# Latent attention: the content and the rotated part of a head stacked into one 128-row tile

## The chip, the cores and the metric

The kernel runs on one core of a Trainium2 chip. The metric is the time of one execution in microseconds (us) on the device; a run is an execution, and the median of the runs stands for a kernel. The engines of the core are TensorE (PE in the rows, with PEld for its weight loads), VectorE (DVE), ScalarE (ACT), GpSimd (POOL) and SyncE (SP, which only issues transfers here). Each runs its own program in order, and they wait for each other on semaphores.

## The reference

The reference runs two model blocks on 512 tokens of width 1024, the second with two layers. The change is in the first mixer of those two layers, latent attention with 8 heads. Queries and keys of a head have two parts: a content part of 64 numbers and a rotated part (rotary position) of 32 numbers; the rotated key is the same for all heads.

```python
q = (rmsnorm(c_q, g) @ mla_w_uq[l]).reshape(B, S, 8, 64 + 32)
kv = (rmsnorm(c_kv, g) @ mla_w_ukv[l]).reshape(B, S, 8, 64 + 64)
k_rot = broadcast_to(apply_rope(k_pe, cos_m, sin_m), (B, S, 8, 32))
q_a = concatenate([q[..., :64], apply_rope(q[..., 64:], cos_m, sin_m)], -1)
k_a = concatenate([kv[..., :64], k_rot], -1)
y_a = causal_softmax_attention(q_a, k_a, kv[..., 64:], 96 ** -0.5)
```

The attention works on blocks of 128 queries; block i sees the first 128(i+1) keys. The dot product over 96 numbers is the sum of the product over the 64 content numbers and the product over the 32 rotated ones.

## The kernel before

Activations lie transposed: channels on the 128 partitions, tokens along the free axis. A dense product (`lin`, L897) runs over the whole array in three passes of split weights; its weights come by DMA, ACT writes their high halves (`whi`, L1858), DVE their low halves (`wlo`, L2953), chunk by chunk in the order of `weight_plan`.

Latent attention runs over 16 items n = 4j+i per layer (`MLA_ITEMS`): j is one of four pairs of heads, i one of four query blocks, so the width of the scores is w = 128(i+1), that is 128, 256, 384 or 512. The two heads of a pair lie in the two halves of one tile: `QN` and `KN` hold the content parts (rows 0 to 63 the first head, 64 to 127 the second), double-buffered over j. `QR[g]` holds the rotated queries of four heads, 32 rows each, and `KR` the rotated key four times over. For an item PE makes four products in plain float32, two heads of content (L1563, 64 rows each) and two heads of the rotated part (L1566, 32 rows each), that add up in one PSUM bank per head.

The order of the loop is written by hand in each engine's program. In turn n PE does `m_scores(n)`, `m_turn(n-2)` (transposes of the weights, L1574), `m_values(n-3)` (L1585), and at i=1 the key product of the next pair (`m_keys`, bank 7), at i=2 its query product (`m_queries`, bank 7 again). DVE does in turn n: the low part of the pair's output at n-4 (`yal`, L3751, which frees bank 6 for PE's next `m_values`), `m_scores(n)` (mask and minimum out of PSUM, L3735), `m_weights(n-1)` (reciprocal and scaling of `mp`, L3741 and L3745), and at i=1 `m_keys(j+1)`: a `wlo`, then the copy of the keys out of bank 7 (`kn`, L3727). ACT does in turn n: `yah` (L2601), `m_turn(n-2)` (`mpt`, L2595), `m_weights(n)` (exponential, L2588), `whi` for later chunks, and at i=2 the copy of the next pair's queries (`qn`, L2578).

A rotation is a product with a permutation on PE (L1508), times sine on DVE into `TMP` (`tm`, L3641), times cosine in place on POOL (L4177), and a sum on DVE: L3715 for the key, L3722 for each group of four heads. The second group's rotation stands in turn n=1. `("as", l, n)` names the end of the scores of item n, `("ap", l, n, b)` the scaled weights, `("aT", ...)` the transposed ones.

PE's score step is

```python
q.wait_ge(("mqn", l, j), ("mkn", l, j), ("mq", l, j // 2), ("kr", l))
for b in range(2):
    r = slice(64 * b, 64 * b + 64)
    e.matmul(ps[b][:, 0:w], QN[j % 2][r, own], KN[j % 2][r, 0:w], start=True, stop=False, skip_group_check=True)
for b in range(2):
    r = slice(64 * (j % 2) + 32 * b, 64 * (j % 2) + 32 * b + 32)
    m = e.matmul(ps[b][:, 0:w], QR[j // 2][r, own], KR[r, 0:w], start=False, stop=True, skip_group_check=True)
```

Of the kernel before, what the change touches and what calls it, by code (L numbers as in the profile page):

```python
# [110 lines left out]
def weight_plan():  # L111
# [8 lines left out]
    def S(name, idx, k0, kt, cols, banks, halves=2):  # L120
        i = raw_only(name, idx, k0, kt, cols, banks)
        units.append((i, halves, ("raw", i, 0, kt * plan[i][5])))
# [142 lines left out]
    for l in range(2):  # L265
# [4 lines left out]
        moving("w_in_2", (l,), D, IN_OFF[5], 512, (0, 1, 2, 3))  # L270

        def rope_queries(g):
            S("mla_w_uq_2", (l,), 0, 3, [("c", 96 * h + 64, 32) for h in range(4 * g, 4 * g + 4)], (7 - g,))

        def pair(j):
            S("mla_w_ukv_2", (l,), 0, 2, [("c", 128 * h, 64) for h in (2 * j, 2 * j + 1)], (7 if j else 5,))
# [137 lines left out]
def build(nc, A, out):  # L414
# [288 lines left out]
    CL = at("cl", [128, 5, TL], F32R, oX0 + 26 * KB)  # L703
    C = Buf(CH, CL)
    VM = at("vm", [128, 4, 512], F32, W)
    KR = at("kr", [128, TL], F32, W + 8 * KB)[:, :]
    QN = ring("qn", 2, W + 10 * KB)
    KN = ring("kn", 2, W + 14 * KB)
    QR = ring("qr", 2, W + 18 * KB)
    TMP = ring("tm", 2, W + 22 * KB)  # L710
    MP = ring("mp", 6, W + 26 * KB)
    MMASK = at("mmask", [128, TL], F32, W + 38 * KB)[:, :]
    MPT = ring("mpt", 4, oX0 + 36 * KB)
# [144 lines left out]
    def fence(name):  # L858
        return [(name, n) for n in ("pe", "act", "dve", "pool")]
# [3 lines left out]
    def pe_program(q):  # L863
# [646 lines left out]
        for l in range(2):  # L1510
# [33 lines left out]
            def m_rope(g):  # L1544
                lin("mla_w_uq_2", C, cr, ONE, ((3, 0),))
                yield
                rotate(4 if g == 0 else 6, ("mq", l, g), PM, QR[g], ("mraw", l, g))

            def m_queries():
                lin("mla_w_uq_2", C, cr, ONE, ((3, 0),))  # L1550
# [4 lines left out]
            def m_scores(n):  # L1555

                j, i = MLA_ITEMS[n]
                own, w = slice(128 * i, 128 * i + 128), 128 * (i + 1)
                ps = [bank(2 * (n % 2) + b, ("am", l, n, b)) for b in range(2)]
                q.wait_ge(("mqn", l, j), ("mkn", l, j), ("mq", l, j // 2), ("kr", l))  # L1560
                for b in range(2):
                    r = slice(64 * b, 64 * b + 64)
                    e.matmul(ps[b][:, 0:w], QN[j % 2][r, own], KN[j % 2][r, 0:w], start=True, stop=False, skip_group_check=True)  # L1563
                for b in range(2):
                    r = slice(64 * (j % 2) + 32 * b, 64 * (j % 2) + 32 * b + 32)
                    m = e.matmul(ps[b][:, 0:w], QR[j // 2][r, own], KR[r, 0:w], start=False, stop=True, skip_group_check=True)  # L1566
                m.then_inc(q.did("as", l, n))

            def m_turn(n):
# [276 lines left out]
    def act_program(q):  # L1846
# [682 lines left out]
        for l in range(2):  # L2529
# [45 lines left out]
            def m_queries(j):  # L2575
                i = chunk("mla_w_uq_2")
                q.wait_ge(("mm", i), *(f2 if j < 2 else [("as", l, 4 * j - 5)]))
                e.activation(QN[j % 2], PS[7], ACT.Copy, scale=96.0 ** -0.5).then_inc(q.did("ev", i, 0))  # L2578
                q.note("mqn", l, j)

            def m_weights(n):
# [360 lines left out]
    def dve_program(q):  # L2942
# [706 lines left out]
        for l in range(2):  # L3649
# [61 lines left out]
                    b_low(2 * g - 1)  # L3711
            b_low(6)
            rotate(6, ("kr", l), KR, COSM, SINM, TMP[1], *f2)
            q.wait_ge(("rot0", "kr", l), ("rotc", "kr", l))
            e.tensor_tensor(KR, KR, TMP[1], ALU.add).then_inc(q.did("kr", l))  # L3715

            def m_rope(g):
                chunk("mla_w_uq_2")
                yield
                rotate(4 if g == 0 else 6, ("mq", l, g), QR[g], COSM, SINM, TMP[0], *(f2 if g == 0 else [("mq", l, 0)]))  # L3720
                q.wait_ge(("rot0", "mq", l, g), ("rotc", "mq", l, g))
                e.tensor_tensor(QR[g], QR[g], TMP[0], ALU.add).then_inc(q.did("mq", l, g))  # L3722

            def m_keys(j):
                i = chunk("mla_w_ukv_2")
                q.wait_ge(("mm", i), *(f2 if j < 2 else [("as", l, 4 * j - 5)]))
                e.tensor_copy(KN[j % 2], PS[plan[i][6][0]]).then_inc(q.did("ev", i, 0))  # L3727
                q.note("mkn", l, j)

            def m_scores(n):  # L3730
# [24 lines left out]
            next(rope)  # L3755
            chunk("mla_w_ukv_2")
            next(rope, None)
            m_keys(0)
            chunk("mla_w_uq_2")
            rope = m_rope(1)  # L3760
            next(rope)
            for n in range(16 + 4):
                if n >= 4:
                    m_values(n - 4)
                if n < 16:
                    m_scores(n)
                if 0 <= n - 1 < 16:
                    m_weights(n - 1)
                if n in (16, 17):
                    chunk("w_in_2")  # L3770
                j, i = divmod(n, 4)
                if n == 1:
                    next(rope, None)
                if j < 3 and i == 1:
                    m_keys(j + 1)
                if j < 3 and i == 2:
                    chunk("mla_w_uq_2")
                if n == 1:
                    b_low(7)
                if n == 2:  # L3780
                    b_rest(7)
# [298 lines left out]
    def pool_program(q):  # L4080
# [98 lines left out]
        for l in range(2):  # L4179
# [2 lines left out]
            square_sums(f"q{l}", 2)  # L4182
            q.note(f"end_latent{l}", "pool")
            q.wait_ge(*fence(f"end_latent{l}"), ("c2",))
            e.memset(MMASK[:, 0:384], 0.0).then_inc(q.did("mmask0", l))
            e.tensor_copy(MMASK[:, 384:512], CAUSAL).then_inc(q.did("mmask", l))
            rotate(("kr", l), KR, COSM)
            for g in range(2):
                rotate(("mq", l, g), QR[g], COSM)
            q.note(f"end_mla{l}", "pool")  # L4190
            q.note(f"end_sb{l}", "pool")
            for j in range(4):
# [355 lines left out]
```

## Time and profile before

| | |
|---|---|
| median of 3 runs | 3602.13 us (3602.01 to 3602.97) |
| span of the profiled execution | 3601.9 us |
| PE busy | 3528.8 us, 98% of the span |
| DVE, ACT, POOL busy | 60%, 45%, 17% |
| granted TensorE clock, mean | 0.995 |

The profiled execution's span runs from its first to its last instruction and is 0.2 us below the median of the runs. The latent attention of the first layer lies from about 1799 to 1870 us in the span, that of the second from about 2725 to 2796 us. A row of the timeline gives start, time from first start to last end, engine, line, operation, output<-inputs, the shape and the count of merged instructions, and in brackets how long the engine sat idle before it and which instruction ended that. A float32 product leaves two records, so "x4" behind L1563 is two products.

### The profile page before, as it was taken

The page shows a single profiled execution, that of the slowest core. Times are in us where ns is not written, and L with a number is a line of the kernel's source. Part 1 is how long each engine was busy: PE and PEld are TensorE (multiplying, and loading weights), DVE is VectorE, ACT ScalarE, POOL GpSimd, SP SyncE. Part 2 cuts the span into 40 slices and gives each one's busy share as a digit, 9 for nine tenths or more (in the row PEclk, how much of TensorE's full clock was granted, in tenths as well). Part 3 has the DMA queues.
Part 4 walks back from the last instruction along what each step waited for, and adds up shares of the span by engine and source line. Part 5 has one row for each costly group of instructions (what it writes and reads, how often), then busy time and mean ns, then how long its engine had stood idle before and what let it go on. Part 6 is the DMA issues. An engine that isn't in the chain of part 4 may idle for free.

```text
span 3601.9 us, 48925 instructions
## 1 busy us (share of the span) xinstructions
PE 3528.8 (98%) x19524; PEld 3022.3 (84%) x19524; DVE 2178.0 (60%) x3405; ACT 1637.7 (45%) x2902; POOL 621.5 (17%) x457
## 2 busy tenths in 40 slices
PE   8999999999999999999999999999999999999999
PEld 6898889999989777888767778889986777888998
DVE  4838797666665465445656443677756554348775
ACT  4246545444452563233457332444445744245444
POOL 0100043222210000000100001444410000125442
PEclk8999999999999999999999999999999999999999
DMA  7610332222234232233211323232221132332322
GB/s 264 204 43 1 117 124 65 71 71 71 62 148 163 71 119 83 92 102 98 83 53 54 104 87 98 95 104 96 101 93 55 47 100 82 97 116 86 104 99 77
DMA packets 127524, 342.06 MB, mean 95 GB/s; under 512 B 12992, under 2 KB 45632, under 8 KB 126784
## 3 DMA queue, kind: packets, MB, share of 16 engines
q1 hardware_dynamic: 118800, 306.42, 25.8%
q10 hardware_dynamic: 8496, 32.51, 2.6%
q8 instruction: 154, 2.52, 0.3%
q14 instruction: 74, 0.61, 0.1%
HBM read 330.49 MB, written 2.10 MB: 92 GB/s over the span
## 4 chain that ended last, share of the span: by engine, by line
PE 81%; DVE 7%; ACT 3%; issue 1%; POOL 1%; DVEq 0%; ACTq 0%; POOLq 0%
PE ps L897 34%; PE ps L1281 15%; PE ps L1800 10%; PE ps L1333 5%; PE ps L952 5%; PE ps L933 2%; PE ps L1645 1%; DVE wlo L2953 1%; PE ps L1456 1%; PE ps L1444 1%; PE ps L1435 1%; DVE prod L3027 1%; PE ps L1165 1%; PE ps L1138 1%; ACT whi L1858 1%
## 5 line engine op out<-in xcount | busy, mean ns | idle before, releaser
L2953 DVE TENSOR_TENSOR wlo<-raw,whi 128x1024 fp32r<-128x1024 f32 (+3 forms) x583 | 634.2, 1094 | 513.0 <-ACT whi L1858 512.9
L1858 ACT ACTIVATE whi<-raw 128x1024 fp32r<-128x1024 f32 (+3 forms) x583 | 498.3, 857 | 625.3 <-PE ps L897 182.7
L897 PE MATMUL ps<-bh,whi 128*128 128x512 f32 x768 | 307.0, 400 | 0.0
L897 PE MATMUL ps<-bh,wlo 128*128 128x512 f32 x768 | 299.2, 390 | 0.5 <-DVE wlo L2953 0.5
L897 PE MATMUL ps<-bl,whi 128*128 128x512 f32 x768 | 299.2, 390 | 0.0
L897 PE MATMUL ps<-ah,wlo 128*128 128x384 f32 (+1 forms) x768 | 247.1, 362 | 1.2 <-DVE wlo L2953 1.2
L897 PE MATMUL ps<-ah,whi 128*128 128x384 f32 (+1 forms) x768 | 247.6, 363 | 0.0
L897 PE MATMUL ps<-al,whi 128*128 128x384 f32 (+1 forms) x768 | 246.8, 362 | 0.0
L4092 POOL TENSOR_TENSOR sq<-sq,sq 128x512 f32<-128x512 f32 x50 | 75.9, 1518 | 809.4 <-ACT sq L1913 809.3
L1800 PE MATMUL ps<-uh,whi 128*128 128x512 f32 x504 | 196.2, 389 | 0.0
L1800 PE MATMUL ps<-ul,whi 128*128 128x512 f32 x504 | 196.2, 389 | 0.0
L1800 PE MATMUL ps<-uh,wlo 128*128 128x512 f32 x504 | 196.1, 389 | 0.0
L897 PEld LDWEIGHTS ps<-bh,whi 128*128 128x128 f32 x768 | 144.2, 188 | 38.3 <-issue 7.8
L897 PEld LDWEIGHTS ps<-bh,wlo 128*128 128x128 f32 x768 | 144.2, 188 | 31.5 <-DVE wlo L2953 1.0
L897 PEld LDWEIGHTS ps<-bl,whi 128*128 128x128 f32 x768 | 144.3, 188 | 31.0 <-issue 2.4
L897 PEld LDWEIGHTS ps<-ah,wlo 128*128 128x128 f32 x768 | 141.4, 188 | 16.6 <-DVE wlo L2953 1.5
L897 PEld LDWEIGHTS ps<-ah,whi 128*128 128x128 f32 x768 | 141.6, 188 | 15.3
L897 PEld LDWEIGHTS ps<-al,whi 128*128 128x128 f32 x768 | 141.4, 188 | 14.8
L3027 DVE SCALAR_TENSOR_TENSOR prod<-aw,silu 128x1024 f32<-128x1024 f32 x112 | 142.6, 1273 | 4.2
L1281 PE MATMUL ps<-bh,whi 128*128 128x256 f32 x480 | 137.3, 286 | 4.3 <-DVE bl L3949 3.0
L1281 PE MATMUL ps<-bh,wlo 128*128 128x256 f32 x480 | 136.0, 283 | 0.0
L1281 PE MATMUL ps<-bl,whi 128*128 128x256 f32 x480 | 135.8, 283 | 0.0
(537 smaller groups left out, 9061.3 us busy)
## 6 DMA issues: line engine op xcount, KB each, us to landing
raw<-weights_d SPq DMA_DIRECT2D x401, 512.0 KB, 3.5
aw<-ada_d ACTq DMA_DIRECT2D x56, 512.0 KB, 4.2
aw<-ada_d SPq DMA_DIRECT2D x40, 512.0 KB, 7.8
raw<-weights_d SPq DMA_DIRECT2D x80, 256.0 KB, 2.6
x<-weights_d SPq DMA_DIRECT2D x30, 512.0 KB, 4.5
raw<-weights_d SPq DMA_DIRECT2D x44, 192.0 KB, 2.3
x<-nab_d SPq DMA_DIRECT2D x24, 256.0 KB, 2.7
x<-x_t_d SPq DMA_DIRECT2D x4, 1024.0 KB, 5.5
```

The lines of the kernel that those rows point to most:

```text
L897: m = e.matmul(p[:, 0:n], tiles(w, i)[:, k, :], xs[:, x0 + k, c0:c0 + n], start=pi == 0 and k == 0 and ti == 0, stop=i == job and k == kt ...
L933: m = e.matmul(p[:, 0:w_], tiles(w, i)[:, k, :], xs[:, k, c0:c0 + w_], start=n == 0 and ti == 0, stop=n == 7 and ti == 2, skip_group_check ...
L952: m = e.matmul(p, xs[:, x0 + 2 * g + k, c0:c0 + 128], tiles(w, i)[:, k, :], start=g == 0 and k == 0 and pi == 0, stop=g == chunks - 1 and ...
L1138: m = e.matmul(p[:, 128 * c:128 * c + 128], XK[l % 2][:, cc], XQ[l % 2][:, cc], start=True, stop=True, skip_group_check=True)
L1165: m = e.matmul(p[:, 128 * c:128 * c + 128], l_, r_, start=j == 0, stop=j == len(terms) - 1, skip_group_check=True)
L1281: m = e.matmul(PS[b][:, 0:w_], tiles(w, key)[:, k, :], x[:, k, :], start=start and k == 0 and ti == 0, stop=stop and k == 3 and ti == 2, s ...
L1333: m = e.matmul(PS[plan[i][6][si]][:, 0:n], tiles(w, i)[:, k, :], x[:, s_, c0:c0 + n], start=k == 0 and w is WHI and x is F0H, stop=k == b ...
L1800: m = e.matmul(p, tiles(w, i)[:, k, :], x[:, up_slot(t), :], start=k == 0 and ti == 0, stop=k == 7 and ti == 2, skip_group_check=True)
L1858: e.activation(like(flat(WHI, key), src), src, ACT.Copy).then_inc(q.did("hi", key))
L2953: e.tensor_tensor(lo, src, hi.bitcast(F32), ALU.subtract).then_inc(q.did("lo", key))
L3027: e.scalar_tensor_tensor(PROD[n], w, 1.0, SILU[n][:, v, :], ALU.mult, ALU.mult, accum_out=MOD[:, i, 4 * cg + g, v:v + 1]).then_inc(q.did(" ...
L4092: e.tensor_tensor(SQ[0], SQ[0], SQ[1], ALU.add).then_inc(q.did("sqacc", S, k))
```

## The change

`QF` and `KF` take the place of `QN`, `KN` and of the rotated parts in the products. They hold, for each of the two heads b of a pair, a tile of 128 rows: for b=0 the content part in rows 0 to 63 and the rotated part in rows 64 to 95 or 96 to 127, for b=1 the rotated part in the upper half and the content part in rows 64 to 127. The rotated half of `KF` holds the rotated key in 32 of its 64 rows and zeros in the others, so the rotated queries of the other pair that lie in `QF` beside the right ones are multiplied by zero. PE makes one product of 128 rows per head and item.

```diff
         def rope_queries(g):
-            S("mla_w_uq_2", (l,), 0, 3, [("c", 96 * h + 64, 32) for h in range(4 * g, 4 * g + 4)], (7 - g,))
+            S("mla_w_uq_2", (l,), 0, 3, [("c", 96 * h + 64, 32) for h in (4 * g + 1, 4 * g + 3, 4 * g, 4 * g + 2)], (7 - g,))
...
+    NOPE = (slice(0, 64), slice(64, 128))
+    ROPE = (slice(64, 128), slice(0, 64))
...
-                q.wait_ge(("mqn", l, j), ("mkn", l, j), ("mq", l, j // 2), ("kr", l))
+                q.wait_ge(("mqn", l, j), ("mkn", l, j), ("mq", l, j), ("kr", l, 1, 1))
                 for b in range(2):
-                    r = slice(64 * b, 64 * b + 64)
-                    e.matmul(ps[b][:, 0:w], QN[j % 2][r, own], KN[j % 2][r, 0:w], start=True, stop=False, skip_group_check=True)
-                for b in range(2):
-                    r = slice(64 * (j % 2) + 32 * b, 64 * (j % 2) + 32 * b + 32)
-                    m = e.matmul(ps[b][:, 0:w], QR[j // 2][r, own], KR[r, 0:w], start=False, stop=True, skip_group_check=True)
+                    m = e.matmul(ps[b][:, 0:w], QF[j % 2][b][:, own], KF[j % 2][b][:, 0:w], start=True, stop=True,
+                                 skip_group_check=True)
...
-                e.activation(QN[j % 2], PS[7], ACT.Copy, scale=96.0 ** -0.5).then_inc(q.did("ev", i, 0))
+                e.activation(QF[j % 2][0][NOPE[0], :], PS[7][NOPE[0], :], ACT.Copy, scale=96.0 ** -0.5).then_inc(q.did("mqe", l, j))
+                e.activation(QF[j % 2][1][NOPE[1], :], PS[7][NOPE[1], :], ACT.Copy, scale=96.0 ** -0.5).then_inc(q.did("ev", i, 0))
...
-            q.wait_ge(("rot0", "kr", l), ("rotc", "kr", l))
-            e.tensor_tensor(KR, KR, TMP[1], ALU.add).then_inc(q.did("kr", l))
+            q.wait_ge(("rot0", "kr", l), ("rotc", "kr", l), ("kzero", l))
+            for n in range(2):
+                for b in range(2):
+                    r = slice(64 - 64 * b + 32 * n, 96 - 64 * b + 32 * n)
+                    e.tensor_tensor(KF[n][b][r, :], KR[r, :], TMP[1][r, :], ALU.add).then_inc(q.did("kr", l, n, b))
...
-                e.tensor_tensor(QR[g], QR[g], TMP[0], ALU.add).then_inc(q.did("mq", l, g))
+            def m_rotated(j):
+
+                q.wait_ge(("rot0", "mqr", l, j // 2), ("rotc", "mqr", l, j // 2), *(f2 if j < 2 else [("as", l, 4 * j - 5)]))
+                for b in range(2):
+                    r = ROPE[b]
+                    e.tensor_tensor(QF[j % 2][b][r, :], QR[j // 2][r, :], TMP[0][r, :], ALU.add
+                                    ).then_inc(q.did(*(("mq", l, j) if b else ("mqa", l, j))))
...
-                e.tensor_copy(KN[j % 2], PS[plan[i][6][0]]).then_inc(q.did("ev", i, 0))
+                p = PS[plan[i][6][0]]
+                e.tensor_copy(KF[j % 2][0][NOPE[0], :], p[NOPE[0], :]).then_inc(q.did("mke", l, j))
+                e.tensor_copy(KF[j % 2][1][NOPE[1], :], p[NOPE[1], :]).then_inc(q.did("ev", i, 0))
...
                 if n == 1:
+                    m_rotated(1)
                     next(rope, None)
                 if j < 3 and i == 1:
                     m_keys(j + 1)
+                    if j:
+                        m_rotated(j + 1)
...
+            e.memset(KFT[ROPE[0], 0, :, :], 0.0).then_inc(q.did("kzero0", l))
+            q.wait_ge(("kzero0", l))
+            e.memset(KFT[ROPE[1], 1, :, :], 0.0).then_inc(q.did("kzero", l))
+            q.wait_ge(("kzero", l))
+            rotate(("kr", l), KR, COSM)
             e.memset(MMASK[:, 0:384], 0.0).then_inc(q.did("mmask0", l))
             e.tensor_copy(MMASK[:, 384:512], CAUSAL).then_inc(q.did("mmask", l))
-            rotate(("kr", l), KR, COSM)
```

`KR`, `QR` and one `TMP` move to space in which later the outputs `YS[0]` of the third and fourth pair are written; the rest of the diff is such names.

On PE the place is turn n=4 of a layer (j=1, i=0, w=128), between the transposes and values of turn n=3 and the transposes of turn n=4. `fix` is the identity, `mp` the weights, `mpt` their transposes, `vm` the values. Before:

```order
L1574 MATMUL ps<-fix,mp_304 128x128 x2
L1574 MATMUL ps<-fix,mp_305 128x128 x2
L1585 MATMUL ps<-mpt_309,vm 64x128
L1585 MATMUL ps<-mpt_310,vm 64x128
L1563 MATMUL ps<-kn_297,qn_295 128x128 x2
L1566 MATMUL ps<-kr,qr_298 128x128 x2
L1574 MATMUL ps<-fix,mp_306 128x128 x3
L1574 MATMUL ps<-fix,mp_307 128x128 x3
```

Now:

```order
L1575 MATMUL ps<-fix,mp_302 128x128 x2
L1575 MATMUL ps<-fix,mp_303 128x128 x2
L1586 MATMUL ps<-mpt_307,vm 64x128
L1586 MATMUL ps<-mpt_308,vm 64x128
L1566 MATMUL ps<-kf,qf 128x128 x2
L1575 MATMUL ps<-fix,mp_304 128x128 x3
L1575 MATMUL ps<-fix,mp_305 128x128 x3
```

The two products of 64 rows and the two of 32 rows have become two of 128 rows; nothing else on PE moves.

On DVE the first place is turn n=1, from the scaling of item 0's weights to the masking of item 2's scores ("ISA" is that masking, L3735; `bt` and `bl` belong to a norm that is finished here). Before:

```order
L3745 TENSOR_SCALAR mp_303<-mp_303,tiny 128x128
L3641 TENSOR_TENSOR tm_300<-ps,tab 128x512
L3722 TENSOR_TENSOR qr_299<-qr_299,tm_300 128x512
L2953 TENSOR_TENSOR wlo<-raw,whi 128x256
L3727 COPY kn_297<-ps 128x512
L3697 SCALAR_TENSOR_TENSOR bt_278<-x,small,rs_0_272 128x512
L3704 TENSOR_TENSOR bl<-bt_277,bh 128x512
L3735 ISA mp_306,tiny<-ps,mmask 128x384
```

Now:

```order
L3758 TENSOR_SCALAR mp_301<-mp_301,tiny 128x128
L3732 TENSOR_TENSOR qf<-qr_294,tm_296 64x512 x2
L3643 TENSOR_TENSOR tm_296<-ps,tab 128x512
L2955 TENSOR_TENSOR wlo<-raw,whi 128x256
L3739 COPY kf<-ps 64x512
L3740 COPY kf<-ps 64x512
L3699 SCALAR_TENSOR_TENSOR bt_278<-x,small,rs_0_272 128x512
L3706 TENSOR_TENSOR bl<-bt_277,bh 128x512
L3748 ISA mp_304,tiny<-ps,mmask 128x384
```

One sum of 128 rows has left and two of 64 rows have come ahead of the sine product; the one copy of the keys has become two of 64 rows.

The second place is turn n=5 (turn n=9 has the same rows), between the scaling of item 4's weights and the masking of item 6's scores. Before:

```order
L3745 TENSOR_SCALAR mp_304<-mp_304,tiny 128x128
L3745 TENSOR_SCALAR mp_305<-mp_305,tiny 128x128
L2953 TENSOR_TENSOR wlo<-raw,whi 128x256
L3727 COPY kn_296<-ps 128x512
L3735 ISA mp_302,tiny<-ps,mmask 128x384
```

Now:

```order
L3758 TENSOR_SCALAR mp_302<-mp_302,tiny 128x128
L3758 TENSOR_SCALAR mp_303<-mp_303,tiny 128x128
L2955 TENSOR_TENSOR wlo<-raw,whi 128x256
L3739 COPY kf<-ps 64x512
L3740 COPY kf<-ps 64x512
L3732 TENSOR_TENSOR qf<-qr_295,tm_296 64x512 x2
L3748 ISA mp_300,tiny<-ps,mmask 128x384
```

Three instructions more stand ahead of the masking of that item.

## Rows read from the trace of the kernel before

**Rows 1.** Busy time by engine in the latent attention of the first layer.
```profile
core 0: us, PE busy (x) PEld busy (x) DVE busy (x) ACT busy (x) POOL busy (x), PEclk, DMA share, GB/s
1798.80:1870.00 71.20, 69.59 (x429) 43.01 (x428) 43.58 (x135) 42.89 (x120) 3.89 (x3) 1.00 0.16 52
```

**Rows 2.** Timeline of PE, first layer, turns n=0 to n=3.
```profile
1813.88 0.49 PE L1563 MATMUL ps<-kn,qn 64*128 64x128 f32 x4
...
1814.72 0.70 PE L1563 MATMUL ps<-kn,qn 64*128 64x256 f32 x4
...
1820.89 0.49 PE L897 MATMUL ps<-ch,whi 128*128 128x512 f32 x1 [0.35 <-DVE kn L3727]
...
1823.17 1.13 PE L1563 MATMUL ps<-kn,qn 64*128 64x512 f32 x4
...
1825.28 0.66 PE L1574 MATMUL ps<-fix,mp 128*128 128x128 f32 x4
```

**Rows 3.** Timeline of PE, first layer, the transposes of turn n=4.
```profile
1827.94 0.85 PE L1574 MATMUL ps<-fix,mp 128*128 128x128 f32 x6 [0.79 <-DVE mp L3745]
```

**Rows 4.** Timeline of PE, second layer, turns n=11 and n=12.
```profile
2784.06 0.44 PE L1585 MATMUL ps<-mpt,vm 128*64 128x128 f32 x4
...
2785.58 0.85 PE L1574 MATMUL ps<-fix,mp 128*128 128x128 f32 x6 [0.24 <-DVE mp L3745]
```

**Rows 5.** Timeline of 30 ns at the start of item 15's content products.
```profile
1866.74 0.70 PE L1563 MATMUL ps<-kn,qn 64*128 64x512 f32 x2
```

**Rows 6.** Timeline of PE, the eight transposes of turn n=13.
```profile
1861.83 1.09 PE L1574 MATMUL ps<-fix,mp 128*128 128x128 f32 x8
```

**Rows 7.** Timeline of DVE, first layer, ahead of turn n=0 and in turn n=1.
```profile
1808.50 0.69 DVE L3641 TENSOR_TENSOR tm<-ps,tab 128x512 f32<-128x512 f32 x1 [4.70 <-PE ps L1508]
...
1811.03 0.68 DVE L3727 COPY kn<-ps 128x512 f32<-128x512 f32 x1
...
1816.10 0.42 DVE L3735 CUSTOM_DVE_ANT_0 mp<-ps,mmask 128x256 f32<-128x256 f32 x1 [0.75 <-PE ps L1566]
...
1816.99 1.58 DVE L3745 TENSOR_SCALAR mp<-mp,tiny 128x128 f32<-128x128 f32 x2
...
1819.20 0.69 DVE L3722 TENSOR_TENSOR qr<-qr,tm 128x512 f32<-128x512 f32 x1
1819.81 0.42 DVE L2953 TENSOR_TENSOR wlo<-raw,whi 128x256 fp32r<-128x256 f32 x1
1820.15 0.69 DVE L3727 COPY kn<-ps 128x512 f32<-128x512 f32 x1
```

**Rows 8.** Timeline of ACT, second layer, turns n=10 and n=11.
```profile
2779.86 1.05 ACT L1858 ACTIVATE whi<-raw 128x1024 fp32r<-128x1024 f32 x1
2781.46 0.60 ACT L2578 ACTIVATE qn<-ps 128x512 f32<-128x512 f32 x1 [0.56 <-PE ps L897]
2781.96 0.59 ACT L2601 ACTIVATE yah<-ps 128x512 fp32r<-128x512 f32 x1
```

**Rows 9.** Timeline of POOL, first layer.
```profile
1800.16 1.30 POOL L4177 TENSOR_TENSOR kr<-kr,tab 128x512 f32<-128x512 f32 x1 [16.87 <-PE ps L1508]
...
1817.19 1.29 POOL L4177 TENSOR_TENSOR qr<-qr,tab 128x512 f32<-128x512 f32 x1 [7.35 <-PE ps L1508]
```

**Rows 10.** Timeline of DVE, first layer, turns n=6 and n=7.
```profile
1835.79 0.56 DVE L3735 CUSTOM_DVE_ANT_0 mp<-ps,mmask 128x384 f32<-128x384 f32 x1 [1.01 <-PE ps L1566]
...
1840.57 0.69 DVE L3751 TENSOR_TENSOR yal<-ps,yah 128x512 fp32r<-128x512 f32 x1 [1.85 <-ACT yah L2601]
1841.58 0.69 DVE L3735 CUSTOM_DVE_ANT_0 mp<-ps,mmask 128x512 f32<-128x512 f32 x1 [0.32 <-PE ps L1566]
```

**Rows 11.** Timeline of DVE, second layer, turns n=9 to n=11.
```profile
2777.46 0.68 DVE L3727 COPY kn<-ps 128x512 f32<-128x512 f32 x1
...
2782.58 0.69 DVE L3751 TENSOR_TENSOR yal<-ps,yah 128x512 fp32r<-128x512 f32 x1 [0.42 <-ACT yah L2601]
2783.59 0.69 DVE L3735 CUSTOM_DVE_ANT_0 mp<-ps,mmask 128x512 f32<-128x512 f32 x1 [0.32 <-PE ps L1566]
```

More of the change, by code:

```diff
@@ L705, in build @@
     VM = at("vm", [128, 4, 512], F32, W)
[L706 to L710, printed above, removed]
+    KR = at("kr", [128, TL], F32, oX0 + 4 * KB)[:, :]
+    QR = [at(f"qr{g}", [128, TL], F32, o)[:, :] for g, o in enumerate((oX0 + 6 * KB, oX0 + 14 * KB))]
+    TMP = [at(f"tm{g}", [128, TL], F32, o)[:, :] for g, o in enumerate((W + 24 * KB, oX0 + 12 * KB))]
+    QFT = at("qf", [128, 2, 2, TL], F32, W + 8 * KB)
+    KFT = at("kf", [128, 2, 2, TL], F32, W + 16 * KB)
+    QF = [[QFT[:, b, p, :] for b in range(2)] for p in range(2)]
+    KF = [[KFT[:, b, p, :] for b in range(2)] for p in range(2)]
+    NOPE = (slice(0, 64), slice(64, 128))
+    ROPE = (slice(64, 128), slice(0, 64))
     MP = ring("mp", 6, W + 26 * KB)
@@ L1546, in m_rope @@
                 yield
-                rotate(4 if g == 0 else 6, ("mq", l, g), PM, QR[g], ("mraw", l, g))
+                rotate(4 if g == 0 else 6, ("mqr", l, g), PM, QR[g], ("mraw", l, g))
             def m_queries():
@@ L3719, in m_rope @@
                 yield
-                rotate(4 if g == 0 else 6, ("mq", l, g), QR[g], COSM, SINM, TMP[0], *(f2 if g == 0 else [("mq", l, 0)]))
-                q.wait_ge(("rot0", "mq", l, g), ("rotc", "mq", l, g))
-                e.tensor_tensor(QR[g], QR[g], TMP[0], ALU.add).then_inc(q.did("mq", l, g))
+                rotate(4 if g == 0 else 6, ("mqr", l, g), QR[g], COSM, SINM, TMP[0], *(f2 if g == 0 else [("mq", l, 1)]))
+            def m_rotated(j):
[4 more added lines that the diff above has]
+                                    ).then_inc(q.did(*(("mq", l, j) if b else ("mqa", l, j))))
             def m_keys(j):
@@ L3757, in dve_program @@
             next(rope, None)
+            m_rotated(0)
             m_keys(0)
@@ L4184, in pool_program @@
             q.wait_ge(*fence(f"end_latent{l}"), ("c2",))
+            e.memset(KFT[ROPE[0], 0, :, :], 0.0).then_inc(q.did("kzero0", l))
[3 more added lines that the diff above has]
+            rotate(("kr", l), KR, COSM)
             e.memset(MMASK[:, 0:384], 0.0).then_inc(q.did("mmask0", l))
             e.tensor_copy(MMASK[:, 384:512], CAUSAL).then_inc(q.did("mmask", l))
-            rotate(("kr", l), KR, COSM)
             for g in range(2):
-                rotate(("mq", l, g), QR[g], COSM)
+                rotate(("mqr", l, g), QR[g], COSM)
             q.note(f"end_mla{l}", "pool")
```

## The prediction

> **What bounds the kernel now.** I read the page first: PE is busy 98% of the span, so the question is always whether an edit shortens what PE does or what PE waits for. Then the busy time of the stage: in the 71.2 us of a layer's latent attention PE is busy 69.6, DVE 43.6 and ACT 42.9, at a granted clock of 1.00 [rows 1]. That looks like slack on DVE and ACT, but a share hides the order, so the timelines come next. PE does sit idle here, always for DVE: for the copy of the next pair's keys in turn n=2 [rows 2], for the scaled weights `mp` in turn n=4 [rows 3] and, 0.24 us each, in turns n=8 and n=12 [rows 4]. So each pair of heads starts with PE waiting for a chain on DVE. What PE saves ahead of such a wait is worth only what the chain lets through.
>
> **What PE saves.** An item of width 128 takes 0.84 us from its first score product to the next instruction, in two groups, content and rotated, of 0.42 each; one of width 512 takes 2.11 [rows 2]. That is a straight line: (2.11 - 0.84)/384 = 3.31 ns a column and 0.84 - 128 x 0.00331 = 0.42 us fixed, 0.21 a group. The two heads of a group run side by side: two records of 0.69 us each lie within 0.70 us [rows 5]. So a record costs 3.31/4 = 0.83 ns a column and two of them share that time. In the new form each head has a product of its own over all 128 rows, two records, one head after the other: 4 x 0.83 = 3.31 ns a column again. Rows that allow this price: eight 128-row records of 128 columns take 1.09 us, at most 0.136 each, where 0.83 ns gives 0.106 [rows 6]. So the streaming is not halved, it is the same; what can go is the fixed part. The 0.21 us stand where PE goes from products of 64 rows to 32 and from 32 to 128. The new products have 128 rows, like the transposes behind them, and I take both away: 0.42 us an item, 32 items, 13.3 us. The bounds are 0 (the 0.21 belong to any product that follows another kind) and 13.3.
>
> The Trainium skill says the same of this place from both sides: "TensorEngine Tiling (Array Packing)", section Key Properties, has it that a change of tiling mode drains the engine, and section Theoretical Speedup promises up to twofold for 64 rows. By the twofold rate alone the columns cost the same in both forms and the sum of PE's gain is 0; with the drains it is the 13.3 us. Rows 5 show the twofold rate at work and rows 2 the 0.21 us at each change, so the trace agrees with both.
>
> **What DVE, ACT and POOL pay.** The new tiles are filled in pieces of 64 or 32 rows. The trace has no DVE instruction of 512 columns on fewer than 128 rows; the bounds are a share by rows (0.3 for a half) and the full duration of 0.69 with the next instruction behind its end, and I take between them what 128 rows cost, 0.61 from one start to the next [rows 7], since these pieces have as many columns. A layer has 3 more sums for the key, 6 more for the queries and 4 more copies of keys: 13 x 0.61 = 7.9 us. ACT copies the queries in two pieces, 0.50 us more a pair [rows 8].
>
> Hidden: the key's three sums (1.83 us) stand ahead of a wait of DVE of 4.70 us for the first queries' rotation [rows 7]; without that wait item 0 would start 0.8 later. The first pair's copy ends at 1811.7, and item 0 starts at 1813.88 [rows 2, 7], so one sum and one copy more (1.22) still leave 1.0. POOL's two clears and the mask that now stands behind the key's rotation: POOL waited 16.87 us before that rotation, which ends at 1801.5 [rows 9], and the mask is first read after item 0's scores, 13 us later. No transfer is moved.
>
> Not hidden, turn by turn. D is by how much later than before PE stands at that point of its program, minus if earlier; each chain is followed from the last thing that DVE waited PE for:
>
> *Turn n=2.* From item 1's scores (1816.10) to the copy's end (1820.84) DVE runs without a gap [rows 7]. Items 0 and 1 hand over 0.83 earlier; the chain loses a sum and gains two sums and a copy, +1.22. PE, which itself would be 1.25 early, goes on at D = +0.39. Within the chain the scaling of 1.58 us lies beside POOL's 1.29 [rows 7, 9]; I let both shift together. If they part, the chain is some 1.1 shorter.
>
> *Turn n=4.* The `mp` that PE awaits [rows 3] is the end of the same chain, so what items 3 and 4 save is waited away: D = +0.39.
>
> *Turns n=5 to 8.* Items 5, 6 and 7 bring 1.25: D = -0.86. On DVE two sums and a copy now stand before item 6's masking, which had 1.01 spare [rows 10]; it comes 1.83 - 1.01 - 0.03 = 0.79 later. ACT's exponential and `whi` follow it, then two copies of queries, and `yah`; `yal` ends about 1841.25 where it did 1841.18. But item 7's scores are now ready at 1840.67, so their masking starts 0.57 late, and PE gets `mp` at D = -0.86 + 0.57 = -0.29.
>
> *Turns n=9 to 12.* The same with a `whi` of 1024 columns, 1.05 us [rows 8], and no spare time: the copy's end (2778.06) ran straight into item 10's masking. DVE's chain is early by 0.29 + 0.42 = 0.71 and 1.83 longer: 1.12 late. `whi` then ends at 2781.98, the two copies at 2782.96, so `yah` is 1.0 late, `yal` ends 2784.20 [rows 11]. PE, for itself at D = -1.54, waits for bank 6 until 2784.25 where it had gone on at 2784.06 [rows 4]: D = +0.19. Item 11's masking starts at 2784.20 in place of 2783.59, and PE gets its `mp` at D = +0.61.
>
> *Turns n=13 to 15* have no copies: 3 x 0.42 come through, D = -0.64.
>
> The rows of the second layer repeat those of the first, so two layers give -1.3 us. The profiled span of 3601.9 becomes 3600.6; the median of the runs is 0.2 above that span, so 3602.1 becomes 3600.8. Of 13.3 us, 12 turn into waits.
>
> By the Trainium skill, "VectorE: DVE Perf Modes", section Two Vector instructions with no wait between them, an instruction that starts in another group of 32 partitions than the one ahead of it is held until that one has finished. The pieces do that; no row here shows it. By that rule the pieces cost the upper of the two bounds, 0.69.
>
> **Rivals.** *All comes through*: DVE has 27 us of idle time in the stage [rows 1], and if the waits did not grow, 3602.1 - 13.3 = 3588.8. Against it stand the three places, where DVE already ends last.
>
> *The products halve*: if the heads did not run side by side, one product for two would save half of 16 x 1.48 us (the mean item, 0.42 + 320 x 0.00331) a layer, 3578. Rows 5 speak against it.
>
> *The change does not do what it says*: the 0.21 us are each product's own. Nothing is gained, and the chains cost 1.22 in turn n=2, 0.17 in turn n=8 and 1.36 in turn n=12, 2.75 a layer: 3607.6. Rows 6 speak against it, eight records without such a gap.
>
> *Slower*: the 0.21 us are a weight load that nothing covers, and with all 128 rows in use each of an item's 4 records shows it. Then an item pays 0.84 and gets 0.42: 32 x 0.42 = 13.4 us, and 1.22 a layer in turn n=2 on top, 3617.9. It passes 0.2% from 0.142 us a load on (32 x (0.57 - 0.42) + 2.4 = 7.2). Against it: 0.136 at most for load and product of a record together [rows 6].
>
> **How the numbers follow.** About 0.2% (7.2 us) is what a measurement can tell here. The forecast has 0.76, its own range is 3595 to 3602.4: at 0.69 a piece some ten of them on these chains cost 0.8 a layer more, 3602.4; if turn n=2's scaling parts from POOL, 1.1 a layer less, 3598.6; at 0.3 a piece D would be -0.83 after turns n=2 and n=4, -2.08 after n=8, -2.24 after n=12 and -3.5 at the end, 3595. All comes through 0.09, the products halve 0.02, no gain 0.08, slower 0.05. Faster by over 0.2% are the first two rivals, 0.11; slower 0.05; the rest, 0.84, lies within. The range takes in the forecast with its bounds and the rival without gain: 3595 to 3608.
>
> **What would show it.** Right: score products of 128 rows in one group of about 0.43 us at width 128 and 1.69 at 512, transposes right behind; PE idle some 2 us in turn n=2, over 1 us in turn n=4, and between 1.5 and 2 us in turn n=11, for `yal`, which no row before has; DVE pieces of 0.6 to 0.7 us. Wrong: pieces of 0.3 us, or PE not idle in turn n=11 (then the gain comes through), or groups of 0.8 us and more at width 128 (then the switches were not it).

## The result and the profile after

| kernel | median of the runs, us | lowest to highest | runs |
|---|---|---|---|
| before | 3603.12 | 3602.01 to 3604.78 | 20 |
| changed | 3609.79 | 3605.15 to 3615.22 | 20 |

The ratio is 1.0017, with an interval of 1.0011 to 1.0023: 6.7 us slower, within the 0.2% that I called no change, but 9.0 us above the forecast of 3600.8 and outside the range of 3595 to 3608. One thing is new against the kernel before: its runs lay within 3 us of each other, those of the changed kernel some 10 us apart. And every run's time, of either kernel, stands some 2 us above its own span, not the 0.2 us on which I had built the forecast.

The profiled execution of the changed kernel (3605.15) happens to be the fastest of the 20. In this view of PE in the first layer, turns n=0 to n=4, "x4" behind L1566 is now one item (two products of two records), and a row of "x8" is two items under the shape of the first; the rows answer to [rows 2, 3].

```profile
1797.12 1.02 PE L1512 MATMUL ps<-kr,c 128*128 128x512 f32 x2
...
1811.86 1.47 PE L1566 MATMUL ps<-kf,qf 128*128 128x128 f32 x8
1813.16 1.02 PE L1512 MATMUL ps<-qr,c 128*128 128x512 f32 x2
...
1816.69 0.38 PE L1575 MATMUL ps<-fix,mp 128*128 128x128 f32 x2
1819.77 0.80 PE L901 MATMUL ps<-ch,whi 128*128 128x512 f32 x1 [2.70 <-DVE kf L3740]
1820.37 0.63 PE L901 MATMUL ps<-cl,whi 128*128 128x512 f32 x1
1820.80 0.63 PE L901 MATMUL ps<-ch,wlo 128*128 128x512 f32 x1
...
1822.93 0.52 PE L901 MATMUL ps<-cl,whi 128*128 128x512 f32 x1
1823.29 0.40 PE L901 MATMUL ps<-ch,wlo 128*128 128x512 f32 x1
1823.52 1.88 PE L1566 MATMUL ps<-kf,qf 128*128 128x512 f32 x4
1825.24 0.60 PE L1575 MATMUL ps<-fix,mp 128*128 128x128 f32 x4
...
1827.43 0.85 PE L1575 MATMUL ps<-fix,mp 128*128 128x128 f32 x6 [0.58 <-DVE mp L3758]
```

The score step does what was forecast: items 0 and 1 (384 columns) take 1.30 us from 1811.86 to 1813.16, and item 3 (512 columns) 1.72, where it took 2.11 in [rows 2]. The wait for the key copy has grown from 0.35 to 2.70 us. Behind it stands something that no row of before has: the products L901 start 0.43 us apart (1820.37, 1820.80) and not 0.23, until about 1823.1, and then 0.23 again. The view by stretches says what that is:

```profile
1816.00:1819.70 3.70, 1.07 (x5) 1.00 0.07 9
1819.70:1823.50 3.80, 3.73 (x9) 0.55 0.12 43
1823.50:1827.00 3.50, 3.35 (x17) 1.00 0.41 119
```

(The columns are the stretch, its length, busy time of PE and records, granted clock, DMA share, GB/s.) The granted clock is 0.55 over the second stretch: for nearly all of it PE has the lower of its two levels, 1.2 and not 2.4 GHz. Below, this is called a fall of the clock. Of the first stretch, just before, PE was busy for 1.07 us of 3.70.

The second long wait is in turn n=11, for `yal` as forecast; a shorter one for `yal` in turn n=7, of 0.76 us, I had not forecast. The rows are of turns n=7, 8, 11 and 12 and of the last values, and answer to [rows 4].

```profile
1840.93 0.44 PE L1586 MATMUL ps<-mpt,vm 128*64 128x128 f32 x4 [0.76 <-DVE yal L3764]
...
1842.77 0.85 PE L1575 MATMUL ps<-fix,mp 128*128 128x128 f32 x6 [0.76 <-DVE mp L3758]
...
1858.13 0.44 PE L1586 MATMUL ps<-mpt,vm 128*64 128x128 f32 x4 [2.26 <-DVE yal L3764]
...
1859.98 0.85 PE L1575 MATMUL ps<-fix,mp 128*128 128x128 f32 x6 [0.76 <-DVE mp L3758]
...
1883.07 1.90 PE L1586 MATMUL ps<-mpt,vm 128*64 128x128 f32 x28
```

Of the kernel before, these rows give the same places (the key's rotation, turn n=8, the last values):

```profile
1799.06 1.02 PE L1508 MATMUL ps<-kr,c 128*128 128x512 f32 x2
...
1843.57 0.85 PE L1574 MATMUL ps<-fix,mp 128*128 128x128 f32 x6 [0.24 <-DVE mp L3745]
...
1883.31 1.90 PE L1585 MATMUL ps<-mpt,vm 128*64 128x128 f32 x28
```

From the key's rotation to the end of the last values, called a layer below, is one measure for all kernels, since the rest of the program is the same. The stretches of PE before and after, first and second layer:

```profile
1799.06:1885.21 86.15, 84.54 (x525) 1.00 0.15 49
2725.44:2811.60 86.16, 84.56 (x525) 1.00 0.15 49
```

```profile
1797.12:1884.97 87.85, 79.73 (x461) 0.98 0.15 48
2725.01:2812.84 87.83, 79.67 (x461) 0.98 0.15 48
```

A layer is 1.7 us longer. PE is busy 4.8 us less in it, and idle 8.1 us (87.85 - 79.73) where it was idle 1.6.

### The profile page after: what moved, and what is told of

Read it like the earlier page. It is cut to its first block, busy times and chain, and to the rows that moved or that the text cites. A ratio compares the mean times of both kernels' runs of the same rounds, so it can differ in the third digit from the quotient of the medians.

```text
span 3603.2 us, 48709 instructions
## 1 busy us (share of the span) xinstructions
PE 3517.4 (98%) x19396; PEld 3028.4 (84%) x19396; DVE 2196.5 (61%) x3431; ACT 1642.6 (46%) x2910; POOL 624.2 (17%) x461
## 4 chain that ended last, share of the span: by engine, by line
PE 80%; DVE 7%; ACT 3%; issue 1%; POOL 1%; DVEq 0%; ACTq 0%; POOLq 0%
PE ps L901 34%; PE ps L1285 15%; PE ps L1801 10%; PE ps L1337 5%; PE ps L956 5%; PE ps L937 2%; PE ps L1646 1%; DVE wlo L2955 1%; PE ps L1460 1%; PE ps L1448 1%; PE ps L1439 1%; DVE prod L3029 1%; PE ps L1169 1%; ACT whi L1859 1%; PE ps L1142 1%
## 5 line engine op out<-in xcount | busy, mean ns | idle before, releaser
L901 PE MATMUL ps<-bh,whi 128*128 128x512 f32 x768 | 307.2, 400 | 0.0
L901 PE MATMUL ps<-bh,wlo 128*128 128x512 f32 x768 | 299.4, 390 | 0.5 <-DVE wlo L2955 0.5
L901 PE MATMUL ps<-bl,whi 128*128 128x512 f32 x768 | 299.4, 390 | 0.0
L901 PE MATMUL ps<-ah,wlo 128*128 128x384 f32 (+1 forms) x768 | 247.1, 362 | 1.2 <-DVE wlo L2955 1.2
L901 PE MATMUL ps<-ah,whi 128*128 128x384 f32 (+1 forms) x768 | 247.8, 363 | 0.0
L901 PE MATMUL ps<-al,whi 128*128 128x384 f32 (+1 forms) x768 | 246.9, 362 | 0.0
L901 PEld LDWEIGHTS ps<-bh,whi 128*128 128x128 f32 x768 | 144.2, 188 | 38.3 <-issue 7.8
L901 PEld LDWEIGHTS ps<-bh,wlo 128*128 128x128 f32 x768 | 144.2, 188 | 31.7 <-DVE wlo L2955 1.0
L901 PEld LDWEIGHTS ps<-bl,whi 128*128 128x128 f32 x768 | 144.3, 188 | 30.9 <-issue 2.4
L901 PEld LDWEIGHTS ps<-ah,wlo 128*128 128x128 f32 x768 | 141.3, 188 | 16.4 <-DVE wlo L2955 1.5
L901 PEld LDWEIGHTS ps<-ah,whi 128*128 128x128 f32 x768 | 141.5, 188 | 15.3
L901 PEld LDWEIGHTS ps<-al,whi 128*128 128x128 f32 x768 | 141.5, 188 | 14.9
```

The lines of the kernel that those rows point to most:

```text
L901: m = e.matmul(p[:, 0:n], tiles(w, i)[:, k, :], xs[:, x0 + k, c0:c0 + n], start=pi == 0 and k == 0 and ti == 0, stop=i == job and k == kt ...
```

## The experiments

The two theories were CHAIN (DVE's chains, longer than forecast, eat PE's saving) and CLOCK (the waits also bring the granted clock down, by a different amount in each execution).

**The changed kernel again, three times** (no edit).

> The changed kernel unaltered, one more profiled execution. Two theories of the 6.7 us by which the runs of the changed kernel lie above those of the kernel before. CLOCK: after the 2.70 us for which PE waits in turn n=2 the granted clock falls to its lower level for a stretch whose length differs between executions; in the profiled execution it was the shortest (3.8 us in each layer, eight products at 0.43 us in place of 0.23), so that run was the fastest of 20. Then this execution lies above 3605 us, and its PE products in the two stages stand at 0.43 us in more or other places. CHAIN: the clock is a side matter, the chains on DVE are simply longer; then the time above 3605 us shows as idle time of PE, and not more than some eight products a layer are slow.

> The changed kernel unaltered, a third profiled execution, to set its time against the number of stretches of 3.4 us at the lower clock. With two such stretches in the two stages the span was 3603.2, with four 3607.5. CLOCK: the time of this execution follows the number of stretches behind the waits, between 0.4 and 2 us each, the rest of each layer being as long as in the other two. RIVAL: the layers differ in the waits themselves (other lengths of the idle times of PE in turns n=2, 4, 7, 8, 11 and 12), and the stretches are a side effect.

> The changed kernel unaltered, a fourth profiled execution. The three so far have one, two and one stretches of 3.4 us at the lower clock in each of the two layers, and 87.85, 89.3 to 89.8 and 87.8 us a layer. CLOCK: a layer with one stretch, behind turn n=2, takes 87.8 us again and each further one adds 1.4 to 2 us, so the span is 3603 to 3605 with two in all, 3605 to 3607 with three and so on. RIVAL: a layer with one stretch takes 1 us more or less than 87.8, so that the number of stretches does not set the time.

The first of them took 3609.48 us, next to the median of all runs, and is the one to compare with the fastest execution:

```profile
1798.00:1887.30 89.30, 81.16 (x461) 0.96 0.15 47
2727.40:2817.22 89.82, 81.18 (x461) 0.96 0.15 47
```

Its waits of over 2 us are the same to 0.02 us, but each layer has two stretches at the lower clock, in the first layer behind turns n=2 and n=11, in the second behind n=8 and n=11. (With no fall behind n=2 there, PE is earlier at item 4 and waits 0.48 us for the query copy and 1.23 for `mp`, where it had waited 0.58.) Of the 4.3 us between the two spans 3.4 lie in the two layers. The stretch behind turn n=11 of the first layer:

```profile
1858.91 0.44 PE L1586 MATMUL ps<-mpt,vm 128*64 128x128 f32 x4 [2.27 <-DVE yal L3764]
1859.28 0.71 PE L1566 MATMUL ps<-kf,qf 128*128 128x128 f32 x4
1860.75 0.94 PE L1575 MATMUL ps<-fix,mp 128*128 128x128 f32 x6 [0.76 <-DVE mp L3758]
1861.62 1.12 PE L1586 MATMUL ps<-mpt,vm 128*64 128x128 f32 x8
1862.67 2.07 PE L1566 MATMUL ps<-kf,qf 128*128 128x256 f32 x4
```

An item of 256 columns takes 2.07 us in its row, where the execution at full clock there has 1.13. The other two executions have one stretch a layer, behind turn n=2 as in the first profile, and layers of 87.8 to 87.9 us (3606.26 and 3607.70 us; the latter's span, 3605.6, is 0.6 above what I expected, because all that stands ahead of the first layer took 2.5 us more). CLOCK holds for the layers: six with one stretch behind n=2 agree to 0.1 us, and the two with two stretches are 1.5 and 2.0 us longer, at the same waits of over 2 us. It does not explain all of the spread, since what lies outside the layers varies too.

**PE kept busy in turn n=2's wait, twice.**

```diff
-                    for c in range(MLA_ITEMS[n][1] + 1):
+                    for c in list(range(MLA_ITEMS[n][1] + 1)) * (10 if n == 0 else 1):
```

> The changed kernel, but PE turns item 0's weights ten times over (18 transposes of a head more, some 2.2 us, the same bytes into the same banks) in turn n=1's place ahead of the long wait of turn n=2, so that PE is at work for most of the 2.70 us. CLOCK: no product of the stage stands at 0.43 us, the granted clock of the stage is 1.00, the median falls to 3600 to 3603 us and the runs lie within 3 us of each other. CHAIN: the same key copies end at the same time, so the median stays at 3607 to 3611 us and the runs spread as before, 10 us.

> The kernel with item 0's transposes ten times over, once more. In its first profiled execution the first layer had no stretch at the lower clock and took 87.5 us, the second had three and took 91.6. CLOCK by place (a wait decides by its length whether the clock falls behind it): both layers again show the same places, none in the first and three in the second. CLOCK by chance of the execution (the same waits, but not the same falls): the places and the number differ from the first time and between the layers, while the waits of PE stay within 0.1 us of what they were.

Measured 3612.79 us (3610.21 to 3615.49), ratio 1.0024 (1.0015 to 1.0033), and 3613.46 in the second execution on record: neither theory's number. The two executions:

```profile
1798.92:1886.38 87.46, 80.14 (x479) 1.00 0.15 48
2726.45:2818.06 91.61, 84.67 (x479) 0.94 0.14 46
```

```profile
1799.78:1887.89 88.11, 81.56 (x479) 0.98 0.15 48
2728.09:2821.18 93.09, 86.31 (x479) 0.93 0.14 45
```

Behind turn n=2 the clock no longer falls in either layer. But without it the layer is only 0.4 us shorter (87.46 against 87.85): PE is earlier at item 4 and waits there, 0.49 us for the query copy and 1.23 for `mp`, where it had waited 0.58. And in the second layer the clock now falls behind turns n=4, n=8 and n=11, both times (the last stretch twice as long the second time), with the same waits as in the first layer ahead of each place, where it falls behind n=11 in the second execution and nowhere in the first. So the places come back in part, neither "by place" nor "by chance" holds, and the length of one wait does not decide by itself; what else does stays open.

**The kernel before with a later key copy.**

```diff
+                for x in range(3 if j == 1 else 0):
+                    e.tensor_copy(KN[j % 2], PS[plan[i][6][0]]).then_inc(q.did("again", l, x))
+                    q.wait_ge(("again", l, x))
                 e.tensor_copy(KN[j % 2], PS[plan[i][6][0]]).then_inc(q.did("ev", i, 0))
```

> The kernel before, with three more copies of the second pair's keys on DVE in turn n=1 and nothing else (the score step is as it was): PE's wait in turn n=2 becomes some 2.5 to 3 us in place of 0.7. CLOCK: products of 0.43 us behind that wait; some 2 x 2.2 us of idle time plus 2 x 1.6 us or more of slow products, median 3608 to 3617 us, and a spread of the runs of 6 us or more, where the kernel before has 2.8. CHAIN: at most 2 x 2.3 us of idle time and no slow products, median 3604 to 3607 us, spread 3 us.

Measured 3610.21 us (3607.88 to 3611.85), ratio 1.0017 (1.0009 to 1.0026). The profiled execution, the fastest, waits 2.52 us in turn n=2 (0.35 before, not the 0.7 that I wrote) and has no fall:

```profile
1798.77:1887.10 88.33, 84.52 (x525) 1.00 0.15 48
2727.13:2815.47 88.34, 84.54 (x525) 1.00 0.16 48
```

Each layer is 2.2 us longer, the whole of three copies: that chain has no slack, PE's products unchanged. The median lies 2.3 us above this execution, at mean clocks of 0.993 to 0.995, so others probably had falls; no trace shows them. The idle time is CHAIN's, the median lies in CLOCK's range, and the slow products that CLOCK asked for are not shown.

**The sums off the chains, and where they go.** The first kernel moves the second pair's sums to turn n=3, behind item 3's masking:

```diff
-                if n == 1:
-                    m_rotated(1)
+                if n == 2:
                     next(rope, None)
+                if n == 3:
+                    m_rotated(1)
                 if j < 3 and i == 1:
-                    m_keys(j + 1)
                     if j:
                         m_rotated(j + 1)
+                    m_keys(j + 1)
```

> The changed kernel with the sums for the query tiles moved on DVE out of the chains that PE waits for: those of the second pair from turn n=1 to turn n=3 (with the rotation ahead of them to turn n=2, into a buffer of its own), those of the third and fourth pair ahead of the key copies, where DVE waits 1.5 and 2.1 us for the weights. PE's wait in turn n=2 should fall from 2.70 to about 0.6 us, the one for the last values in turn n=11 from 2.26 to about 1. CLOCK: the clock stays at 1.00 in the stages; the chains give back about 3.5 us a layer of the profiled 3605.2, slow products included: median 3596 to 3600 us, runs within 3 us of each other. CHAIN: the same 2 x 2.2 us come off the median of 3609.8: 3604 to 3607 us.

Measured 3606.72 us (3605.43 to 3609.45), ratio 1.0009 (1.0000 to 1.0018). The waits of turns n=2 and n=11 went as expected (0.47 us, and under 1), but I had put the sums a turn too late: PE, which runs ahead of DVE, stood 4.17 us in front of item 4, with a stretch at the lower clock there in each layer. The median lies in CHAIN's range, but through this wait and not for CHAIN's reason.

```profile
1828.16 1.10 PE L1566 MATMUL ps<-kf,qf 128*128 128x128 f32 x4 [4.17 <-DVE qf L3732]
```

With the same lines in turn n=2 (`next(rope, None)` and `m_rotated(1)`, ahead of item 3's masking):

> The changed kernel with the same sums moved as in the run before, but the second pair's rotation and sums to the end of turn n=2, ahead of the masking of item 3, so that PE does not wait for them before item 4 (4.17 us in the last run). CHAIN (the chains on DVE are what the 6.7 us a layer that PE saves go into; falls of the granted clock come with the waits): PE's waits are 0.5 us in turn n=2, at most 1.5 in turn n=4, 0.5 to 1 in turns n=7, 8, 11 and 12 and none over 1.6; each layer from the key's rotation to the last values takes 83 to 84 us where the kernel before takes 86.2 and the changed one 87.8; median 3597 to 3600 us, runs within 4 us. RIVAL (the 128-row products themselves make the clock fall, whatever the waits): three and more falls a layer remain, median 3603 us or more, runs 6 us apart.

Measured 3602.59 us (3601.71 to 3605.38), ratio 1.0000 (0.9991 to 1.0009), layers of 86.02 and 85.92 us. That misses CHAIN's 83 to 84 us a layer by 2 us. The 4.17 us are gone, half of them came back as a wait of 2.08 us for `mp` in turn n=4, and behind it the clock falls once in each layer, not the three times and more of RIVAL.

And with the swap of `m_rotated(j + 1)` and `m_keys(j + 1)` alone:

> The changed kernel with one edit: the sums for the third and fourth pair's query tiles stand ahead of the key copies instead of behind them (turns n=5 and n=9). There DVE waits 1.5 and 2.1 us for the weights' high part, so the two sums of 1.4 us should cost nothing. Turn n=2 with its 2.70 us stays as it is. CHAIN: the wait for yal in turn n=11 falls from 2.26 to some 0.8 us, the layer is 1.3 to 1.6 us shorter, the median 3609.8 goes to 3605 to 3608 us, and the fall of the clock behind turn n=2 stays. RIVAL (the lateness of turn n=11 is that of turns n=2 and n=4 carried on, or that of ACT's two query copies): the wait stays over 1.5 us and the median over 3608 us.

Measured 3603.42 us (3601.61 to 3605.84), ratio 0.9998 (0.9989 to 1.0008): two lines in another order take 6.4 us off the changed kernel, more than expected. The wait for `yal` in turn n=11 falls from 2.26 to 0.84, the layers are 85.96 and 85.76 us long, 2.0 shorter, and in the profiled execution (3602.49 us) no stretch at the lower clock stands behind turn n=11. In the second layer none stands behind turn n=2 either, with its 2.70 us unchanged. The 2.0 us a layer are measured against the fastest execution of the changed kernel; that the other 2.4 of the 6.4 us are falls that no longer come is likely, but one trace does not show it.

**All of PE's waits attacked by order.** On top of the kernel with 3602.59:

```diff
-                if n < 16:
+                if n < 16 and not (n % 4 == 3):
                     m_scores(n)
                 if 0 <= n - 1 < 16:
                     m_weights(n - 1)
+                if n < 16 and (n % 4 == 3):
+                    m_scores(n)
...
-                if n == 1:
+                if n == 12:
                     b_low(7)
-                if n == 2:
+                if n == 13:
                     b_rest(7)
...
                 i = chunk("mla_w_uq_2")
+                if j > 1:
+                    m_values(4 * j - 5)
                 q.wait_ge(("mm", i), *(f2 if j < 2 else [("as", l, 4 * j - 5)]))
...
+            def m_half_keys(j):
+                i = chunk("mla_w_ukv_2")
+                q.wait_ge(("mm", i), *(f2 if j < 2 else [("as", l, 4 * j - 5)]))
+                e.activation(KF[j % 2][0][NOPE[0], :], PS[plan[i][6][0]][NOPE[0], :], ACT.Copy).then_inc(q.did("mke", l, j))
```

> The changed kernel with every wait of PE's in the stage attacked by order alone: the sums as in the last kernel; the work for the next stage's input moved from turns n=1 and 2 to turns 12 and 13; the copy of the values ahead of the query copies on ACT; the scaling of the weights ahead of the masking in turns 3, 7, 11, 15; and one half of each later pair's key copy on ACT. CHAIN: nearly all of the 6.7 us a layer that PE saves comes through, and more: some 79 us a layer, no wait of PE's over 0.8 us, no fall of the clock, median 3587 to 3591 us, runs within 3 us. RIVAL (128-row products bring the falls): falls remain and the median stays above 3594 us.

Measured 3589.37 us (3587.79 to 3590.68; 5 runs, where the other kernels have 11), ratio 0.9961 (0.9949 to 0.9974): faster than both kernels, with no fall in the two layers. The layers, and the longest of the waits that are left:

```profile
1800.31:1879.27 78.96, 77.80 (x461) 1.00 0.16 53
2719.42:2798.41 78.99, 77.82 (x461) 1.00 0.17 53
```

```profile
1856.19 1.07 PE L1575 MATMUL ps<-fix,mp 128*128 128x128 f32 x8 [0.45 <-ACT mpt L2604]
```

**The same order without the stack**, twice (the kernel before with these edits, half of the later key copies on ACT too).

> The kernel before (products of 64 and 32 rows, tiles not stacked) with the same order as the last kernel, half of the later key copies on ACT too. It shows what of the gain is the order and what the stacked tile. CHAIN: the order gives some 2 us a layer here (the waits for mp and for the key copy), 84 us a layer, median 3598 to 3600 us; the difference to the stacked kernel with this order is 5 to 6.7 us a layer, the saving of PE by the prediction's 0.42 us an item. RIVAL (the saving is not real, PE's 0.21 us are paid elsewhere): both kernels with this order come out within 3 us of each other.

> The kernel before with the order of the fastest kernel, once more for its trace, since its profiled execution before this was disturbed. By the medians (3598.8 against 3603.4) each layer should be 2.3 us shorter than the 86.2 of the kernel before, 83.7 to 84 us, with no wait of PE's over 0.5 us in the stage. RIVAL (the order moved time into other waits that the stacked kernel does not have): layers under 83 us in PE's work but waits of 1 us and more.

Measured 3598.79 us (median), ratio 0.9988 (0.9979 to 0.9997). The layers of an execution of 3598.16 us:

```profile
1797.30:1881.43 84.13, 84.13 (x525) 1.00 0.16 50
2721.55:2805.68 84.13, 84.13 (x525) 1.00 0.16 50
```

Here PE never waits, so its busy time is its work: 84.13 us against 77.80 with the stack. The layers differ by 5.2 us and the medians by 9.4, as CHAIN had it: that is what the stack is worth in this order.

## Why the prediction was wrong

**PE's saving: right.** 84.13 - 77.80 = 6.33 us a layer, 0.40 an item, where I had 0.42. The two fixed parts of an item were 0.20 us each, and streaming did not change (item 3 takes 1.72 us, where 512 columns at 3.31 ns are 1.69). That the fixed part belongs to the change from 64 to 32 and to 128 rows fits these rows, since the new products meet the transposes without one; no run changed the rows alone. The rival "no gain" gave a time (3607.6) near the one measured, but its reason is refuted by this.

**Where it went: right in kind.** With the stack's work of 77.8 us, a layer of the changed kernel is 77.8 + 8.1 idle + 1.9 more busy time, most of it at the lower clock, = 87.8. The three long waits stand where I put them: on the key copy in n=2 (2.70 us, forecast some 2), on `mp` in n=4 (0.58 behind the fall of the clock and 1.23 without it, forecast over 1) and on `yal` in n=11 (2.26, forecast 1.5 to 2). That DVE is idle for much of the stage did not help.

**The price of the pieces: the term that was mis-sized.** I took 0.61 us a piece on DVE, and 0.50 us more a pair for the two query copies on ACT. DVE of the changed kernel, first layer, ahead of turn n=0 and in turn n=1:

```profile
1808.01 1.41 DVE L3732 TENSOR_TENSOR qf<-qr,tm 64x512 f32<-64x512 f32 x2 [0.76 <-POOL qr L4194]
1809.34 0.54 DVE L2955 TENSOR_TENSOR wlo<-raw,whi 128x384 fp32r<-128x384 f32 x1
...
1814.25 1.58 DVE L3758 TENSOR_SCALAR mp<-mp,tiny 128x128 f32<-128x128 f32 x2
1815.87 1.40 DVE L3732 TENSOR_TENSOR qf<-qr,tm 64x512 f32<-64x512 f32 x2
1817.38 0.69 DVE L3643 TENSOR_TENSOR tm<-ps,tab 128x512 f32<-128x512 f32 x1
1817.99 0.41 DVE L2955 TENSOR_TENSOR wlo<-raw,whi 128x256 fp32r<-128x256 f32 x1
1818.32 0.68 DVE L3739 COPY kf<-ps 64x512 f32<-64x512 f32 x1
1819.02 0.69 DVE L3740 COPY kf<-ps 64x512 f32<-64x512 f32 x1
1819.75 0.75 DVE L3699 SCALAR_TENSOR_TENSOR bt<-x,small,rs 128x512 f32<-128x512 f32 x1
```

From one start to the next a piece takes 0.70 (1818.32 to 1819.02) and 0.73 (to 1819.75), above even my upper bound of 0.69, since the next instruction starts only behind the end. From the scaling's start to the end of the copies the chain took 5.50 us (1814.25 to 1819.75), against 3.76 before (1816.99 to 1820.75; its start in [rows 7]): 1.74 more, not 1.22. I had priced the two instructions that come on top; but all four pieces, and the scaling ahead of them, hand over some 0.1 to 0.2 us later than their neighbours did before. In turn n=9 four pieces take 2.86 us (from 1849.92 to the masking at 1852.78) in place of one copy of 0.60: 2.26 more, not 1.83. ACT's two query copies there, answering to [rows 8]:

```profile
1855.55 0.57 ACT L2579 ACTIVATE qf<-ps 64x512 f32<-64x512 f32 x1
1856.14 0.59 ACT L2580 ACTIVATE qf<-ps 64x512 f32<-64x512 f32 x1
1856.76 0.60 ACT L2603 ACTIVATE yah<-ps 128x512 fp32r<-128x512 f32 x1
```

They take 1.21 us up to `yah`, where one copy took 0.50: 0.71 more, not 0.50, and `yal` waits for that `yah`.

By the Trainium skill, "VectorE: DVE Perf Modes", section Two Vector instructions with no wait between them, this is what the pieces on DVE should do, and I had given the sentence without taking its price. The trace agrees in the other direction too: the second sum at 1808.01 lies in rows 0 to 63, and the `wlo` behind it, which starts in the same rows, is not held: 1.33 us for the two pieces, 0.72 + 0.61.

**Turn by turn.** D, the lateness against before, each from the key's rotation (turn n=2, for instance, is 1819.77 - 1797.12 = 22.65 against 1820.89 - 1799.06 = 21.83, [rows 2]):

| | forecast | measured | kept busy in n=2, no fall |
|---|---|---|---|
| n=2 | +0.39 | +0.82 | +0.82 |
| n=4 | +0.39 | +1.43 | +1.06 |
| n=8 | -0.29 | +1.14 | +0.78 |
| n=11 | +0.19 | +2.39 | +2.04 |
| n=12 | +0.61 | +2.72 | +2.36 |
| last values | -0.64 | +1.70 | +1.31 |

The last column is the first layer of the kernel that keeps PE busy, in the execution without a fall there, the nearest there is to the changed kernel without falls. In it the error grows with each chain that has pieces: 0.43 us in n=2 and 0.67 by the end of the same chain in n=4, 1.07 in n=8, 1.85 in n=11. At the last values the forecast is 1.95 us a layer too early, 3.9 in all.

**The clock: missing altogether.** I had read a granted clock of 1.00 in the stage [rows 1] and carried it over to waits of 2 us that I forecast myself. In the execution next to the median the falls cost some 89.30 + 89.82 - 2 x 87.46 = 4.2 us, an estimate with that same layer as the one without a fall. **The base** was off too: the sum was made on the median of three runs, 3602.1, and twenty runs of the same kernel have 3603.1 (that the span lies 0.2 us below the time was no true pair either, it is some 2 us in every run). 3.9 + 4.2 + 1.0 = 9.1 us, of 9.0 to explain; that it comes out so closely is partly luck, since the terms are of different executions.

The order experiments show the rest: with the chains taken off PE's path (by order, and with half of the later key copies on ACT), the kernel is 14.0 us faster than before where the change alone lost 6.7, and 4.6 of the 14.0 need no stack.

## What to carry to other kernels

A saving on the busiest engine counts only up to the next wait, so count the instructions that a new layout adds on the engine behind that wait, at the price of the nearest pessimistic row, and move them into that engine's idle places together with the change: two swapped lines were worth some 6 us here. Where a forecast itself contains waits of 2 us on TensorE, put a price on its clock as well: here 0.4 us for a stretch at the lower level that a later wait covered, and 0.7 to 1.5 us for each of the others.

## What the runs showed of the hardware

TensorE's clock fell to 1.2 GHz behind waits of 2.1 to 4.2 us, but also behind pairs of shorter ones (0.78 and 0.76 us; 0.48 and 1.23 us); it did not fall behind 2.70 us in some layers, nor behind 2.52 us in the kernel with later key copies. The changed kernel had two such stretches in three executions and four in another, with the waits over 2 us alike, which makes 3.4 us of the 10 by which its runs differ; what decides where they come stays open. A fall can be nearly free: behind turn n=2 it cost 0.4 us (87.85 against 87.46), since a wait for DVE followed; behind turn n=11 it cost 0.7 us in one layer (88.11 against 87.46) and 1.5 in another (89.30 against 87.85). Pieces of 64 and 32 rows take DVE as long as 128 rows do, 0.68 to 0.69 us each at 512 columns, and where the next instruction starts in another group of rows it starts 0.70 to 0.73 us behind the start of a copied piece, in place of 0.60 to 0.61; the four sums of 32 rows for the key took 2.83 us together.
